# Moving the last four conditioning slots of a hybrid decoder step from the projections into the mixers

## The diff under test

Slots 20 to 23 and the broadcasts 10 and 11 go from MIDDLE into MIXERS, slots 16 to 19 go behind later items, and two small VectorE steps get items of their own. The late pairs use bank 5, bank 2 and a second copy buffer. MIXERS is now part of the list from which the stream of transfers is made, so the four late slots are transferred after the v weights and ahead of the out weights.

```diff
-    ("ada", 14), ("K", 2), ("x", 5), ("ada", 15), ("conv", 5), ("K", 3), ("own", "C"), ("mod", 7), ("ada", 16), ("K", 4), ("ada", 17),
-    ("own", "z"), ("turn_c", 0), ("mod", 8), ("ada", 18), ("k", 0), ("ada", 19), ("K", 5), ("k", 1), ("mod", 9), ("ada", 20),
-    ("ada", 21), ("K", 6), ("k", 2), ("mod", 10), ("ada", 22), ("ada", 23), ("K", 7), ("k", 3), ("mod", 11), ("new", 0),
+    ("ada", 14), ("K", 2), ("x", 5), ("conv", 5), ("K", 3), ("own", "C"), ("ada", 15), ("K", 4), ("mod", 7),
+    ("own", "z"), ("turn_c", 0), ("ada", 16), ("k", 0), ("ada", 17), ("K", 5), ("mod", 8), ("k", 1), ("ada", 18),
+    ("K", 6), ("k", 2), ("cfm", 0), ("ada", 19), ("mod", 9), ("K", 7), ("k", 3), ("near", 0), ("new", 0),
...
 MIXERS = [
-    ("tok", 0), ("tok", 1), ("att", 3), ("att_w", 2), ("pv", 4), ("tok", 2), ("tok", 3), ("turn_v", 3), ("tok", 4), ("att_w", 3), ("pv", 5), ("att_v", 0),
-    ("att_t", 2), ("z", 0), ("seg", 0), ("att_v", 1), ("att_t", 3), ("decay", 0), ("pv", 6), ("state", 0), ("turn_vs", 0), ("split", 0), ("split", 1),
-    ("low", 0), ("low", 1), ("gain", 0), ("att_v", 2), ("y", 0), ("pv", 7), ("att_v", 3), ("gate", 0), ("pv", 8), ("squares", 0), ("pv", 9), ("o", 0),
+    ("tok", 0), ("tok", 1), ("att", 3), ("att_w", 2), ("pv", 4), ("tok", 2), ("tok", 3), ("turn_v", 3), ("tok", 4), ("att_w", 3),
+    ("ada", 20), ("ada", 21), ("pv", 5), ("att_v", 0),
+    ("att_t", 2), ("z", 0), ("seg", 0), ("att_v", 1), ("att_t", 3), ("decay", 0), ("pv", 6), ("mod", 10), ("state", 0), ("turn_vs", 0), ("split", 0), ("split", 1),
+    ("low", 0), ("low", 1), ("gain", 0), ("ada", 22),
+    ("att_v", 2), ("ada", 23), ("y", 0), ("mod", 11), ("pv", 7), ("att_v", 3), ("gate", 0), ("pv", 8), ("squares", 0), ("pv", 9), ("o", 0),
...
-for item_ in [("ada", j) for j in EARLY] + MIDDLE + TAIL:
+for item_ in [("ada", j) for j in EARLY] + MIDDLE + MIXERS + TAIL:
...
+LATE_ADA = 20
...
+        def mod_bank(n):
+            return bk[2 if n >= LATE_ADA // 2 else 6]
+        def part_of(n):
+            return at(5440, TP) if n >= LATE_ADA // 2 else part
...
-                n = FIRST["ada", j]
+                n, bank = FIRST["ada", j], bk[5 if j >= LATE_ADA else 4]
...
+                    if n == LATE_ADA:
+                        pe.wait_ge(S("att_sb"), H)
                     ada(n, True)
...
-                    mm(bk[6][0:OWN, :], cst[:, K_KBC:K_KBC + OWN], part[:, :], start=True, stop=True).then_inc(S("mod_ps"), 1)
+                    if n == LATE_ADA // 2:
+                        pe.wait_ge(S("lg_ready"), 1)
+                    mm(mod_bank(n)[0:OWN, :], cst[:, K_KBC:K_KBC + OWN], part_of(n)[:, :], start=True, stop=True).then_inc(S("mod_ps"), 1)
...
-                v.tensor_copy(part[:, :], bk[4][:, :]).then_inc(S("part_sb"), 1)
+                v.tensor_copy(part_of(c)[:, :], bk[5 if c >= LATE_ADA // 2 else 4][:, :]).then_inc(S("part_sb"), 1)
...
                     v.wait_ge(S("gains_loaded"), 32)
-                    v.wait_ge(S("mod_sb"), 8)
+                    v.wait_ge(S("mod_sb"), 6)
...
                     used(v, FIRST["down", 4 * c + 3])
+                    v.wait_ge(S("mod_sb"), 8)
```

More of the change, by code:

```diff
@@ L477, in ada @@
                     r = 32 * (f % 4)
-                    ins = mm(bk[4][r:r + 2, cols], cT[:, 2 * f:2 * f + 2], w[:, f, :], start=(f < 4), stop=(f >= 4 + 2 * biased))
+                    ins = mm(bank[r:r + 2, cols], cT[:, 2 * f:2 * f + 2], w[:, f, :], start=(f < 4), stop=(f >= 4 + 2 * biased))
                 if biased:
@@ L483, in ada @@
                         half = slice(j % 2 * IT + q * P, j % 2 * IT + (q + 1) * P)
-                        ins = mm(bk[4][32 * q:32 * q + 2, half], cst[0:8, K_HOT8 + 2 * c:K_HOT8 + 2 * c + 2], bada[:, half],
+                        ins = mm(bank[32 * q:32 * q + 2, half], cst[0:8, K_HOT8 + 2 * c:K_HOT8 + 2 * c + 2], bada[:, half],
                                  start=False, stop=True)
@@ L673, in _ @@
                     if n == 1:
-                        pe.wait_ge(S("mod_sb"), 8)
+                        pe.wait_ge(S("mod_sb"), LATE_ADA // 2 - 4)
                     if n:
@@ L779, in _ @@
                 out_half(k, 0).then_inc(used_sem[PLACE[s]], 1)
+            pe.wait_ge(S("mod_sb"), 8)
             for k, (r0, m) in enumerate(((0, OWNP), (OWNP, DT))):
@@ L927, in _ @@
                     act.wait_ge(S("mod_ps"), n + 1)
-                    A(modbc[:, n // 2 - 2, n % 2 * TP:(n % 2 + 1) * TP], bk[6][0:OWN, :], ACT.Copy).then_inc(S("mod_sb"), 1)
+                    A(modbc[:, n // 2 - 2, n % 2 * TP:(n % 2 + 1) * TP], mod_bank(n)[0:OWN, :], ACT.Copy).then_inc(S("mod_sb"), 1)
                 elif kind == "K":
@@ L1239, in _ @@
                     v.memset(small[:, 61:62], 0.0).then_inc(S("c_taps"), 1)
-                elif item == ("mod", 11):
+                elif kind == "near":
                     L(v.tensor_scalar(vmask[:, :], vmask[:, :], -1.0, -BIG, ALU.add, ALU.mult))
@@ L1244, in _ @@
                     L(v.tensor_tensor(near[:, :, :], near[:, :, :], bc(vmask[:, TP - NEAR:TP].unsqueeze(1), [P, H, NEAR]), ALU.add))
-                elif item == ("mod", 10):
+                elif kind == "cfm":
                     v.wait_ge(S("c_gate"), 1)
```

## The computation

```python
def _modulation(c, w, b):                       # w: 1024 x 6144
    m = (jax.nn.silu(c) @ w + b)[:, None, :]
    return jnp.split(m, 6, axis=-1)

def _layer(x, mods, lw, attend, conv_prefix, h0, chunk, lam_init):
    sh1, sc1, ga1, sh2, sc2, ga2 = mods
    h = _rmsnorm(x, g_mix) * (1 + sc1) + sh1
    proj = h @ w_in                             # q, k, v, z, x/B/C, dt
    ...
    o = attend(q, k, v)                         # prompt: causal; sample: 32 pages of cache
    att = _diff_combine(o, ...)
    ssd, h_T = _ssd_branch(...)
    mix = jnp.concatenate([att, ssd], axis=-1).astype(x.dtype) @ w_out
    x = x + ga1 * mix
    h2 = _rmsnorm(x, g_ffn) * (1 + sc2) + sh2
    u = jax.nn.relu(h2 @ w_up)
    x = x + ga2 * ((u * u) @ w_down)
    ...
```

## The kernel as it stood

| | |
|---|---|
| time, median of 3 runs | 385.64 us (384.48 to 386.53) |
| profiled execution | 386.43 us; span of its slowest core 384.9 us |
| busy share of the span | TensorE 87%, VectorE 58%, ScalarE 46%, GpSimd 21% |
| one weight slot from issue to landing (56 into the ring) | 11.5 us |
| copy of a slot pair to `part` (L1090) | 688 ns |

### Profiler output for the unedited kernel

One profiled execution on the slowest core, in us unless ns is written; L12 is line 12 of the kernel. 1 busy time (PEld: TensorE's weight loads), 2 busy tenths in 40 slices (PEclk: granted clock), 3 DMA queues, 4 the chain that ended last, 5 costly groups with the idle time before them and its releaser, 6 DMA issues.

```text
span 384.9 us, 7557 instructions; the slowest of 8 cores (375.0 to 384.9 us)
## 1 busy us (share of the span) xinstructions
PE 334.1 (87%) x2862; PEld 274.9 (71%) x2862; DVE 225.0 (58%) x340; ACT 176.5 (46%) x239; POOL 80.3 (21%) x86
## 2 busy tenths in 40 slices
PE   2865889999998979999999579948769999999992
PEld 0722568977764677768889457638659999999992
DVE  2136384878776443135321703666969888789862
ACT  1414254425358334135533315136075888696731
POOL 1000285004454505441035530200001000000000
PEclk9976579999999989999999955988959999999999
DMA  7999999996998998997245951650907999999900
GB/s 180 320 335 352 316 313 285 311 336 238 330 303 253 332 322 291 303 347 283 100 119 177 283 177 38 217 221 14 406 18 237 358 318 337 338 343 339 411 3 31
DMA packets 18582, 98.49 MB, mean 256 GB/s; under 512 B 3735, under 2 KB 3996, under 8 KB 9076
## 3 DMA queue, kind: packets, MB, share of 16 engines
q1 hardware_dynamic: 12708, 79.98, 61.9%
q0 software_dynamic: 5840, 18.04, 15.2%
HBM read 96.87 MB, written 1.14 MB: 255 GB/s over the span
## 4 chain that ended last, share of the span: by engine, by line
PE 61%; DVE 14%; DMA 11%; issue 6%; ACT 4%; SPq 1%; POOL 1%; DVEq 1%; ACTq 0%; POOLq 0%
PE bank L542 26%; PE bank L534 9%; DMA ring<-in_weights 9%; PE bank L535 8%; DVE ring_r L329 4%; PE bank L478 4%; DMA pages<-in_pages_v,idx 3%; ACT arena L826 2%; PE bank L563 2%; PE bank L652 2%; PE bank L512 1%; PE bank L741 1%; PE bank L695 1%; ACT high_r L320 1%; PE bank L704 1%
## 5 line engine op out<-in xcount | busy, mean ns | idle before, releaser
L534 PE MATMUL bank<-arena_r,high_r 128*128 128x260 f32 x224 | 60.7, 292 | 5.1 <-DVE ring_r L329 5.1
L542 PE MATMUL bank<-ring_r,arena_r 128*72 128x256 f32 (+1 forms) x216 | 62.1, 287 | 0.0
L446 POOL DMA_INDIRECT pages<-in_pages_k,idx x32 | 38.7, 1211 | 99.8 <-PE bank L652 57.7
L535 PE MATMUL bank<-arena_r,high_r 128*128 128x260 f32 x224 | 59.2, 286 | 0.0
L542 PE MATMUL bank<-high_r,arena_r 128*72 128x256 f32 (+1 forms) x304 | 56.5, 287 | 2.7 <-DVE arena_r L1136 2.6
L534 PEld LDWEIGHTS bank<-arena_r,high_r 128*128 128x128 f32 x224 | 43.0, 192 | 10.8 <-issue 10.8
L826 ACT ACTIVATE arena<-bank 128x260 f32<-128x260 f32 (+8 forms) x54 | 23.8, 474 | 56.1 <-PE bank L535 24.9
L329 DVE TENSOR_TENSOR ring_r<-ring,high_r 128x2048 fp32r<-128x2048 f32 x17 | 38.8, 2291 | 16.8 <-ACT high_r L320 16.8
L826 ACT ACTIVATE arena<-arena 128x523 f32<-128x523 f32 (+6 forms) x44 | 25.2, 585 | 43.6 <-DVE arena L1391 19.9
L446 POOL DMA_INDIRECT pages<-in_pages_v,idx x32 | 32.0, 1001 | 57.6 <-PE bank L563 41.4
L542 PEld LDWEIGHTS bank<-high_r,arena_r 128*72 128x72 f32 (+1 forms) x304 | 40.4, 147 | 4.1 <-issue 4.1
(11 more groups left out here) (258 smaller groups left out, 588.6 us busy)
## 6 DMA issues: line engine op xcount, KB each, us to landing
ring<-in_weights SPq DMA_DIRECT2D x56, 1024.0 KB, 11.5
arena<-in_weights SPq DMA_DIRECT2D x12, 1024.0 KB, 10.0
vtk<-in_weights SPq DMA_DIRECT2D x4, 1024.0 KB, 16.3
arena<-in_x_feat SPq DMA_DIRECT2D x2, 1040.0 KB, 9.0
arena<-in_gains SPq DMA_DIRECT2D x2, 288.0 KB
pages<-in_pages_k,idx POOLq DMA_INDIRECT x32, 9.7
pages<-in_pages_v,idx POOLq DMA_INDIRECT x32, 5.9
near<-bias_table POOLq DMA_DIRECT2D x2, 192.0 KB, 9.6
```

The lines of the kernel that those rows point to most:

```text
L446: pool.indirect_dma_start(pages[:, g % 2, q * TP:(q + 1) * TP], None, src, bass.IndirectOffsetOnAxis(idx[:, page:page + 1], 0))\
L534: mm(b0[0:m, 0:HF], w_[:, f, c0:c0 + m], x[:, f, 0:HF], start=st, stop=en)
L535: ins = mm(b1[0:m, 0:HF], w_[:, f, c0:c0 + m], x[:, f, HF:T], start=st, stop=en)
L542: ins = mm(out, x_[:, f, m0:m0 + m], w_[:, j, :], start=start and j == 0 and k == 0, stop=stop and j == len(fs) - 1 and k == 2)
```

## On the chip

Run time went up by 3.0%.

The changed kernel took 397.40 us (median of 4 runs, 395.01 to 399.83) against 386.08 us for the kernel before (median of 4): a ratio of 1.0297, 95% interval 1.0206 to 1.0388. That is 11.3 us slower. The profiled execution took 399.83 us, the span of its slowest core was 398.3 us, and the medians of the two dies were 392.0 and 391.0 us, against 376.3 and 378.6 us before.

The account below looks back on a forecast made before the run. The prediction took TensorE's matmuls to bound the middle stage and late transfers to delay VectorE's gain in the mixers. Sum: 385.6 - 9.3 + 1.6 + 7 = 384.9 us, range 378.5 to 391 us.

Parts of the forecast that it names:

- The 9.3 us by which the middle stage was to end sooner: Middle stage: taken as bound by TensorE's matmuls from 137 to 209 us, it should end about 9.3 us sooner.
- four conditioning slots and two broadcasts, 6.8 us: Middle stage, 137 to 209 us: four slots of 0.97 + 0.31 us and two 0.86 us broadcasts leave TensorE's path, 6.8 us.
- gap ahead of the k weights: Middle stage: most of TensorE's 3.08 us wait closes, 2.5 us, as two slots move behind the k weights.
- Slots 20 and 21 free: Mixers: slots 20 and 21 fall into a stall of TensorE and cost nothing.
- the broadcast of pair 10: Mixers: this broadcast stands before the state matmuls, on the chain, and costs 0.9 us.
- the second copy of a slot pair: Mixers: the second copy costs 0.7 us on VectorE ahead of the gate.
- The queue behind slot 23: Mixers: SyncE's stores and small loads wait until slot 23 is used; gains come 12.5 to 13 us after state, 7 us lost.
- the next broadcast: Mixers: TensorE's next broadcast waits behind the late gain; no time of its own was given.
- The forecast's other way out: Mixers: late transfers cost 11 us, not 7, and page loads slow by 2 us: 391 us; slower overall had chance 0.33.
- the sides of the balance: Whole kernel: 9.3 us won in the middle stage against 1.6 and 7 us lost in the mixers.

## Afterwards

### Why the prediction was wrong

**The main cause of the measured slowdown is the late gain vector.** The small loads that VectorE needs ahead of the gate stand in SyncE's in-order list behind the transfer of the first up weights. With the change that transfer waits until conditioning slot 23 is used, in the middle of the mixers. The gain step then began 17.2 us behind the state matmuls instead of 5.7 us, 11.5 us lost, and VectorE stood 11.29 us in one wait. With the stores and small loads alone put ahead of the waiting transfers the start of the gain step was back at 5.7 us, and the kernel took 386.5 us beside 387.0 to 391.3 us of the kernel before in the same session; the changed kernel had taken 397.4 us beside 386.1 us. With slot 15 at its old place in both, the same move took the ratio to the kernel before from 1.0152 (1.0080 to 1.0224) to 0.9938 (0.9849 to 1.0028).

- **The 9.3 us by which the middle stage was to end sooner are the step that failed.** The prediction counted four conditioning slots and two broadcasts, 6.8 us, as time off TensorE's path, because TensorE read as busy from 137 to 209 us, and 2.5 us of a gap ahead of the k weights as closed. From the start of the fourth page group to the end of the third page values the changed kernel took 94.1 us, before 91.1 us; the stage began 1.2 us sooner, about the 1.28 us of slot 15 that moved behind that start, so 1.8 us were lost. Three things were overlooked. First, of the four slots and two broadcasts only two slots and one broadcast, 3.4 us, left the stretch behind the first k tile, since slots 17 and 18 and broadcast 8 moved into it; it became 1.1 us shorter (69.7 to 68.6 us), with new waits of 1.12 us for a VectorE copy and 0.91 us for ScalarE on the slowest core. Second, the slots ahead of the z projection were cover: z's weights have to be split by ScalarE and VectorE behind the convolution of the last x tile. With slot 15 at its old place, z started 11.5 to 11.7 us behind that tile, no sooner than on the quickest cores before (11.5 us), with two slots fewer ahead of it and TensorE waiting 2.24 us for the split on core 0. Third, the new order put VectorE's copy of slot pair 7 behind the two low splits of z, and the broadcast of that copy ahead of z on TensorE: a wait of 5.34 us. With slot 15 and that broadcast alone put back, the kernel took 393.9 us (ratio 1.0152 against 1.0297, with intervals that overlap), and the first k tile started 3.3 us sooner. Even so it took 88.3 us from the fourth page group to the third page values, 2.8 us less than before and not 9.3.
- **The gap ahead of the k weights closed as forecast, but little came of it.** TensorE waited 3.08 us there before and 0.79 us after, on the slowest cores. From the start of z to the first k tile it took 8.1 to 12.2 us before and 9.6 to 10.5 us after (9.3 to 9.6 us with slot 15 put back), so only the cores that had waited longest gained. On six of the 8 cores the split of the k weights had waited for their transfer; in the changed kernel it waits on all 8 for z's matmuls, on the slowest core 3.02 us.
- **Slots 20 and 21 free, the broadcast of pair 10 and the second copy of a slot pair small (0.9 and 0.7 us): right.** The broadcast took 1.01 us on the chain, the stage from the gain to the end of the gate grew by 0.5 us, and the stage with slots 20 and 21 became shorter, 28.6 to 26.4 us.
- **The queue behind slot 23 was right as a mechanism, but sized 7 us instead of 11.5 us.** The forecast let SyncE's stores and small loads wait until slot 23 is used, issue in 4 us and land in another 4.5 to 5 us. The gains were issued when it was forecast, 7.7 us behind the state's end (249.10 less 241.45). The mis-sized term is the landing: from the first issue of the gains to the end of the wait it took 9.3 us (258.35 less 249.10). From 244 to 259 us the DMA engines were busy 87 to 97% of the time on the slowest core, with two weight slots issued just ahead; what share each transfer had in the delay, no run shows. The Trainium skill, page "DMA: Bandwidth & Descriptors", section "Anatomy of one DMA — SWDGE (gpsimd) path", says that a wait on a semaphore happens on the issuing sequencer ahead of dispatch, and that the DMA engines only consume their queues. The trace agrees for SyncE: its store of k goes out at 246.25 us, about 1 us behind the last matmuls of slot 23.
- **Not in the sum: what stands behind the late gain on TensorE.** The prediction named the next broadcast and gave it no time. The broadcast of the last slot pair waits for a VectorE copy behind the gain step, and the last page values wait behind the broadcast: 2.8 us more from the gate to the norm. With that broadcast alone moved behind the page values, this stretch was 26.8 us and no longer 29.6 us; the kernel took 395.3 to 396.0 us, and by the time alone that isn't told apart from the changed kernel.
- **Not in the sum either: a gain on the side.** With the stores, x_own and gains out of the way, the stage up to the state's end, in which TensorE waits for value pages, took 26.4 us and not 28.6 us, 2.2 us to the good. Put early again, the same transfers made it 30.3 us, with waits for pages of 1.36 and 2.90 us on core 0, and 29.1 us in a second run. The forecast's other way out, page loads slowed by out weights, did not happen in the changed kernel. The Trainium skill, page "DMA: Bandwidth & Descriptors", section "Issuing engines are not separate DMA queues", has transfers of SyncE and GpSimd run on the same 16 engines and interleave. The runs agree, as SyncE's transfers beside GpSimd's page loads are what the 26.4 and 30.3 us differ by.

In sum the forecast had the sides of the balance at -9.3 and +8.6 us; they came out at +1.8 and +12.6 us (-2.2 + 11.5 + 0.5 + 2.8). With both the early transfers and the old place of slot 15 the kernel took 385.2 to 386.7 us, ratio 0.9938 (0.9849 to 1.0028): the late gains and the order around slot 15 together make up the loss, and moving the four slots then brings no gain clear of the noise. By the marks the stretch from the fourth page group to the third page values kept 2.6 us there (88.5 against 91.1 us); the stage up to the state's end, where four of the 8 cores took over 35 us, took more than that back.

### What to carry to other kernels

When a late consumer takes a place in a ring that one in-order list of transfers fills, everything behind the first transfer that waits for it is late as well: look for the small loads further down that list and move them ahead of it. Work taken off an engine that reads as fully busy is worth its duration only where the engine's next input is ready that much sooner, so look up when VectorE and ScalarE deliver that input before counting the gain. Keep a step that waits for a copy out of the way of work that doesn't need it, as the last broadcast here stood ahead of page values that were ready.

### What the runs showed of the hardware that was not expected

A short wait for pages can cost more than itself. In the kernel with the transfers early and slot 15 back, core 1 waited 3.12 us for value pages, and TensorE was busy 9.29 of 13 us from 205 to 218 us; then the granted clock was 0.50 from 218 to 232 us, that is 1.2 GHz, and the same page-value group that takes 1.08 us at full clock took 1.94 us. Core 0 of the same execution waited 2.70 us and was busy 10.76 of those 13 us, and its clock was 0.88 from 218 to 232 us. Core 1 needed 13.1 us from one page-value group to the next (219.6 to 232.7 us), while a core of the changed kernel without such a wait (core 0) needed 7.1 us (221.8 to 228.9 us). In the kernel before, the slowest core did the same: with a wait of 4.92 us for value pages TensorE was busy 4.42 of 10 us from 213 to 223 us, and its clock was 0.50 from 223 to 238 us. In both executions the cores with such an interval of 13 us are the slowest ones, two before (381.1 and 384.9 us, the others 375.0 to 378.6 us) and four with both edits (381.3 to 385.1 us, the others 374.6 to 378.4 us). So it is these cores that set the time.
